# A mixture of experts in fp32: split fp32r products against plain fp32 on four column tiles

**Profile.** One profiled execution on the slowest core, in us unless ns is written; L12 is line 12 of the kernel. 1 busy time (PEld: TensorE's weight loads), 2 busy tenths in 40 slices (PEclk: granted clock), 3 DMA queues, 4 the chain that ended last, 5 costly groups with the idle time before them and its releaser, 6 DMA issues.

```text
span 1190.8 us, 17892 instructions
## 1 busy us (share of the span) xinstructions
PE 1164.2 (98%) x6681; PEld 1009.3 (85%) x6683; DVE 964.7 (81%) x966; ACT 784.8 (66%) x799; POOL 98.9 (8%) x153
## 2 busy tenths in 40 slices
PE   9999999999997999999999999999999999999997
PEld 8999999989965988888888888888888888888885
DVE  7765566586866389898899898898899889889997
ACT  6533355564474387687787777777787777778773
POOL 3050200000062004000000000000000000000210
PEclk9999999999999999999999999999999999999999
DMA  9979993443435569999999999999999999999981
GB/s 284 299 243 410 403 396 111 142 142 142 142 112 181 179 209 389 390 392 396 391 391 395 394 376 388 388 361 388 386 376 372 388 384 374 390 363 359 400 300 42
DMA packets 176184, 374.18 MB, mean 314 GB/s; under 512 B 6785, under 2 KB 46785, under 8 KB 176126
## 3 DMA queue, kind: packets, MB, share of 16 engines
q1 hardware_dynamic: 165342, 335.89, 77.7%
q0 software_dynamic: 10688, 37.50, 8.0%
q10 hardware_dynamic: 96, 0.02, 0.0%
HBM read 341.14 MB, written 32.25 MB: 314 GB/s over the span
## 4 chain that ended last, share of the span: by engine, by line
PE 83%; DVE 8%; issue 3%; ACT 3%; POOL 2%; DMA 0%; DVEq 0%; SPq 0%; ACTq 0%
PE P L687 80%; DVE w_lo L2102 2%; POOL regE L603 2%; ACT w_hi L1525 2%; PE P L1197 1%; DVE xl L2110 1%; DVE hT L2148 1%; PE P L1157 1%; DVE hTl L2153 1%; DMA regD<-in_x_prompt 0%; DVE w_lo L1812 0%; DVE regD L2117 0%; DVE w_lo L1755 0%; DVE regD L2205 0%; PE P L1099 0%
## 5 line engine op out<-in xcount | busy, mean ns | idle before, releaser
L2102 DVE TENSOR_TENSOR w_lo<-ring,w_hi 128x2048 fp32r<-128x2048 f32 x264 | 603.4, 2290 | 76.5 <-ACT w_hi L1525 75.7
L1525 ACT ACTIVATE w_hi<-ring 128x2048 fp32r<-128x2048 f32 x264 | 506.7, 1920 | 171.9 <-PE P L687 171.6
L687 PE MATMUL P<-w_hi,xh 128*128 128x512 f32 x704 | 278.9, 396 | 1.0 <-DVE xl L2110 0.7
L687 PE MATMUL P<-w_hi,xl 128*128 128x512 f32 x704 | 274.7, 390 | 0.0
L687 PE MATMUL P<-w_lo,xh 128*128 128x512 f32 x704 | 274.3, 390 | 0.0
L687 PE MATMUL P<-uh,w_hi 128*128 128x288 f32 x720 | 213.7, 297 | 0.5 <-issue 0.3
L687 PE MATMUL P<-uh,w_lo 128*128 128x288 f32 x656 | 193.0, 294 | 0.0
L687 PE MATMUL P<-ul,w_hi 128*128 128x288 f32 x592 | 174.5, 295 | 0.0
L687 PEld LDWEIGHTS P<-w_hi,xh 128*128 128x128 f32 x704 | 132.3, 188 | 28.5 <-DVE w_lo L2102 1.6
L687 PEld LDWEIGHTS P<-w_hi,xl 128*128 128x128 f32 x704 | 132.1, 188 | 28.2
L687 PEld LDWEIGHTS P<-w_lo,xh 128*128 128x128 f32 x704 | 132.4, 188 | 26.0
(11 more groups left out here) (345 smaller groups left out, 1198.5 us busy)
## 6 DMA issues: line engine op xcount, KB each, us to landing
ring<-in_w_moe_gu SPq DMA_DIRECT2D x160, 1024.0 KB, 8.2
ring<-in_w_moe_down SPq DMA_DIRECT2D x88, 1024.0 KB, 7.8
ring<-in_w_ffn_gu SPq DMA_DIRECT2D x22, 1024.0 KB, 12.3
ring<-in_w_moe_gu SPq DMA_DIRECT2D x32, 512.0 KB, 6.5
x_rows<-QS POOLq DMA_DIRECT2D x23, 512.0 KB, 13.1
ring<-in_w_ffn_down SPq DMA_DIRECT2D x4, 2816.0 KB, 31.5
y_rows<-QS POOLq DMA_DIRECT2D x19, 512.0 KB, 23.2
ring<-in_w_kvf SPq DMA_DIRECT2D x4, 2048.0 KB, 8.1
```

Source lines behind the costliest of these rows:

```text
L687: return pe.matmul(out, lhsT, rhs, start=start, stop=stop, **kw)
L1525: act.activation(w_hi[:, n % AHEAD, :], piece(n), ACT.Copy).then_inc(S("a_hi"), 1)
L2102: dve.tensor_tensor(w_lo[:, n % AHEAD, :], piece(n), w_hi[:, n % AHEAD, :].bitcast(F32), ALU.subtract)\
```

**Starting point.**

| | before |
|---|---|
| median of 3 runs | 1191.84 us (1190.73 to 1192.17) |
| the profiled execution | 1192.01 us, span 1190.8 us |
| PE busy | 1164.2 us (98%) |
| PEld busy | 1009.3 us (85%) |
| DVE busy | 964.7 us (81%) |
| ACT busy | 784.8 us (66%) |
| DMA, mean over the span | 314 GB/s |
| chain that ended last | PE 83%, DVE 8%, issue 3%, ACT 3%, POOL 2% |

**Task.**

```python
D_MODEL, D_FF, N_EXPERTS, TOP_K = 1024, 2816, 8, 2

def swiglu(x, w_gu, w_down):
    gate, up = jnp.split(x @ w_gu, 2, axis=-1)
    return (jax.nn.silu(gate) * up) @ w_down

def moe_swiglu(x, w_router, w_gu, w_down):
    logits = (x @ w_router).astype(jnp.float32)
    top_v, top_i = lax.top_k(logits, TOP_K)
    top_w = jax.nn.softmax(top_v, axis=-1)
    gates = jnp.sum(jax.nn.one_hot(top_i, N_EXPERTS, dtype=jnp.float32) * top_w[..., None], axis=-2)
    out = jnp.zeros(x.shape, jnp.float32)
    for e in range(N_EXPERTS):
        out = out + gates[..., e:e + 1] * swiglu(x, w_gu[e], w_down[e]).astype(jnp.float32)
    return out.astype(x.dtype)
```

**Modification.** The splits are gone. TensorE reads the pieces from the ring as plain fp32. CAP is 96, and the rows are three groups of 32. The array is used as four tiles of 128 rows x 32 columns, each with 32 tokens as its stationary operand. A product is made in three rounds of four matmuls: in round m, tiles 0 to 2 hold token groups 0 to 2 and take column chunk m of the weights, and tile 3 holds token group m and takes chunk 3. A piece of gate and up holds both halves of its columns and is loaded by two DMAs. ScalarE and VectorE keep SiLU, the product, the scaling of the rows and the copies out of PSUM. A slot of the ring is free once TensorE has used the piece.

The core of the diff:

```diff
 NE = 8
-CAP = 128
+CAP = 96
 PASSES = -(-TOK // CAP)
...
+        out += [("gu", u, q) for q in range(n // 128)]
+        if u:
+            out += [("down", u - 1, q) for q in range(UNITS[u - 1][1] // 256)]
...
+TILES = [[(j, j, m) for j in range(3)] + [(3, m, 3)] for m in range(3)]
...
+        x_e = regB[:, 0:KC * CAP].rearrange("p (c n) -> p c n", c=KC)
+        h_t = regC[:, 0:2 * 384].rearrange("p (i n) -> p i n", i=2)
...
             def load_expert(e, it):
...
-                        piece_split(sp, it, before)
+                        piece_used(sp, it, before)
...
             def x_turn(num):
                 pe.wait_ge(S("x_rows"), num * 16)
-                pe.wait_ge(S("e_xl"), num * 2)
                 for half in range(2):
                     for j in range(4):
                         c = 4 * half + j
-                        m = pe.transpose(P[4 + half][:, CAP * j:CAP * j + CAP], xg[:, 128 * c:128 * c + 128], ident[:, :])
+                        m = pe.transpose(P[G[0][1 + half]][:, CAP * j:CAP * j + CAP], xg[:, 128 * c:128 * c + 128], ident[0:CAP, 0:CAP])
                     m.then_inc(S("e_x"), 1)
             def expert(it, p, last):
-                def matmuls(n):
...
-                                m = products(P[(3, 6)[half]][:, :],
...
-                            m = products(P[0][:, :], three(xh[:, c, :], xl[:, c, :], hi[:, 512 * j:512 * j + 512],
...
+                def gate_up(n, u, q):
+                    w = UNITS[u][1] // 4
+                    ks = 256 // w
+                    piece_landed(pe, it, n)
+                    both = piece(n).rearrange("p (k h n) -> p k h n", k=ks, h=2)
+                    for i in range(ks):
+                        k = ks * q + i
+                        if u == 0 and k == 0:
+                            pe.wait_ge(S("e_xs"), it * 2 + 2)
+                        for m in range(3):
+                            for j, g, c in TILES[m]:
+                                a = mm(P[G[u % 2][m]][32 * j:32 * j + 32, 0:2 * w].rearrange("p (h n) -> p h n", h=2),
+                                       x_e[:, k, 32 * g:32 * g + 32], both[:, i, :, w * c:w * c + w], k == 0, k == KC - 1,
+                                       skip_group_check=True)
+                    a.then_inc(S("a_used"), 1)
+                def turned(u, f, g):
+                    if u == 0:
+                        return h_t[:, 0, CAP * f + 32 * g:CAP * f + 32 * g + 32]
+                    at = 128 * f + 32 * g if f < 3 else 128 * g + 96
+                    return h_t[:, u % 2, at:at + 32]
+                def down_round(n, u, f, m):
+                    w = piece(n).rearrange("p (c n) -> p c n", c=2)
+                    at = 256 * (m % 2)
+                    for j, g, c in TILES[m]:
+                        a = mm(P[Y[m // 2]][32 * j:32 * j + 32, at:at + 256], turned(u, f, g), w[:, f % 2, 256 * c:256 * c + 256],
+                               u == 0 and f == 0 and m != 1, u == len(UNITS) - 1 and f == 3, skip_group_check=True)
+                    return a
+                def down(n, u, q):
+                    piece_landed(pe, it, n)
+                    for f in (2 * q, 2 * q + 1):
+                        for m in range(3):
+                            a = down_round(n, u, f, m)
+                    a.then_inc(S("a_used"), 1)
...
+                def turn(u):
+                    pe.wait_ge(S("e_hm"), it * len(UNITS) + (HM + u + 1))
+                    to = P[G[u % 2][0]]
+                    if u == 0:
+                        for f in range(2):
+                            a = pe.transpose(to[:, CAP * f:CAP * f + CAP], hm0[:, 128 * f:128 * f + 128], ident[0:CAP, 0:CAP])
                     else:
...
-                            m = products(bank[:, 0:width], three(xh[:, c, :], xl[:, c, :], hi[:, width * j:width * j + width],
...
-                def ending():
...
-                            m = products(P[(3, 6)[half]][:, :],
...
+                        for m in range(3):
+                            a = pe.transpose(to[:, 128 * m:128 * m + 128], hm[:, m, :], ident[:, :])
+                    a.then_inc(S("e_t"), 1)
...
                 for n, (kind, u, q) in enumerate(PIECES):
...
+                    if kind == "gu":
+                        gate_up(n, u, q)
+                        if u and q == 1:
+                            turn(u - 1)
+                        if n == last_of("gu", 5) and not last:
+                            x_turn(it + 1)
+                        continue
+                    if q == 0:
+                        pe.wait_ge(S("e_ht"), it * len(UNITS) + (u + 1))
                         if u == 0:
                             pe.wait_ge(S("e_y"), it * 2 + 2 * (1 + y_before(p)))
...
+                    if last and u == 5:
                         if q == 0:
                             ending()
                     else:
...
+                        down(n, u, q)
+                    if (u, q) == (4, 0):
                         turn(5)
...
-            def high(it, n):
...
-                act.activation(w_hi[:, n % AHEAD, :], piece(n), ACT.Copy).then_inc(S("a_hi"), 1)
...
-            def rows_high(num, halves=(0, 1)):
...
-                        m = act.activation(xh[:, c, :], P[4 + half][:, CAP * (c % 4):CAP * (c % 4) + CAP], ACT.Copy,
...
+            def y_copy(it, p):
+                act.wait_ge(S("a_used"), it * NPIECE)
+                act.wait_ge(S("y_rows"), it * 32 + 32 * y_before(p))
+                act.activation(ytok[:, 0:512], P[Y[0]][:, :], ACT.Copy).then_inc(S("e_y"), 1)
+                act.activation(ytok[:, 512:768], P[Y[1]][:, 0:256], ACT.Copy).then_inc(S("e_y"), 1)
...
+            def expert(it, p, opening=False):
                 def silu(u):
...
+                    w = UNITS[u][1] // 4
+                    piece_used(act, it, last_of("gu", u))
                     act.wait_ge(S("e_hm"), it * len(UNITS) + (HM + u - 1))
-                    act.activation(sl[:, u % 2, 0:width], P[(0, 7)[u % 2]][:, 0:width], ACT.Silu).then_inc(S("e_silu"), 1)
...
+                    for m in range(3):
+                        a = act.activation(sl[:, u % 2, m, 0:w], P[G[u % 2][m]][:, 0:w], ACT.Silu)
+                    a.then_inc(S("e_silu"), 1)
+                def copy_turned(u):
+                    n = 2 * CAP if u == 0 else 384
+                    act.wait_ge(S("e_t"), it * len(UNITS) + (TURNED + u + 1))
+                    act.activation(h_t[:, u % 2, 0:n], P[G[u % 2][0]][:, 0:n], ACT.Copy).then_inc(S("e_ht"), 1)
+                if opening:
+                    act.wait_ge(S("h_tok"), 6)
+                    for t in range(3):
+                        scatter_rows(t)
+                    act.activation(ytok, htok[:, 0, 0:768], ACT.Copy).then_inc(S("e_y"), 1)
+                else:
+                    y_copy(it, p)
+                for u in range(len(UNITS)):
+                    silu(u)
+                    copy_turned(u)
...
-            def low(it, n):
...
-                dve.tensor_tensor(w_lo[:, n % AHEAD, :], piece(n), w_hi[:, n % AHEAD, :].bitcast(F32), ALU.subtract)\
...
-            def rows_low(num, halves=(0, 1)):
...
-                        m = dve.scalar_tensor_tensor(xl[:, c, :], P[4 + half][:, CAP * (c % 4):CAP * (c % 4) + CAP],
...
+            def scale_x(num):
+                for half in range(2):
+                    dve.wait_ge(S("e_x"), num * 2 + (half + 1))
+                    dve.tensor_tensor(x_e[:, 4 * half:4 * half + 4, :],
+                                      P[G[0][1 + half]][:, 0:4 * CAP].rearrange("p (c n) -> p c n", c=4),
+                                      g_ffn[:, 1, 4 * half:4 * half + 4].unsqueeze(2).to_broadcast([128, 4, CAP]), ALU.mult)\
+                       .then_inc(S("e_xs"), 1)
...
                 def product(u):
...
-                    dve.tensor_tensor(hm[:, 0:width], sl[:, u % 2, 0:width], up, ALU.mult).then_inc(S("e_hm"), 1)
...
-                def hidden_low(u):
...
+                    w = UNITS[u][1] // 4
+                    dve.wait_ge(S("e_silu"), it * len(UNITS) + (u + 1))
+                    dve.wait_ge(S("e_t"), it * len(UNITS) + (TURNED + u))
+                    for m in range(3):
+                        up = P[G[u % 2][m]][:, w:2 * w]
+                        if u:
+                            a = dve.tensor_tensor(hm[:, m, :], sl[:, u % 2, m, :], up, ALU.mult)
+                        else:
+                            dve.tensor_tensor(hm0[:, w * m:w * m + w], sl[0:CAP, 0, m, 0:w], up[0:CAP, :], ALU.mult)
+                            a = dve.tensor_tensor(hm0[32 * m:32 * m + 32, 3 * w:4 * w], sl[96:128, 0, m, 0:w], up[96:128, :], ALU.mult)
+                    a.then_inc(S("e_hm"), 1)
+                for u in range(len(UNITS)):
+                    product(u)
+                    if opening and u == 0:
...
+                if not last:
+                    scale_x(it + 1)
```

(163 more changed lines are left out.)

151 lines of the change are left out of this document (35 added, 116 removed).

**Estimate beforehand.** TensorE was taken to bound the kernel: eight experts at about 91 us instead of 93.8 save 22 us of 1,190, the last 21 us hardly changing, giving 1,170 us, between 1,150 and 1,198.

**Outcome.** Change in run time: +1.9%.

The changed kernel takes 1215.1 us (median of 3 runs, 1213.23 to 1216.22) against 1191.84 us: ratio 1.0194, 95% interval 1.0178 to 1.0209. It is 23 us slower, where 22 us less had been forecast.

What follows compares the result with a forecast made beforehand.

Steps and rivals of the forecast that it cites:

- TensorE sets the time: Expert loop before the change: TensorE busy 99.57 of 100 us, eight experts of 93.8 us making 750 of 1,190 us.
- The column tiles run side by side: Expert products: 396 x (213 + 5 to 13 ns) plus 25 transposes of about 0.11 us, 89 to 92 us an expert.
- So 8 x 2.8 = 22 us go.: Eight experts: each takes about 91 us of TensorE's work instead of 93.8, so the kernel loses 22 us.
- DMA lies just behind: Expert loads: 35.4 MB at 399 GB/s take 89 us, so faster TensorE could gain no more than about 40 us.
- The strongest way to the other side: Expert rounds cost 5% more, from DMA traffic or single-buffered turns: 96 us an expert, kernel about 1,208; slower overall 0.24.
- The second pass for an expert with more than 96 rows: An expert draws more than 96 rows (mean 72), so a second pass of eight experts adds over 600 us; much rarer.

**Why the prediction was wrong.**

The main cause: TensorE's loop over the experts grew to four times its code, from 852 to 3,410 matmul and weight load instructions, and no longer stayed where code is kept, so it was fetched anew at every turn. At each of six jumps back TensorE stood for 5.1 to 5.2 us, waiting for its own instructions. The granted clock fell to half in the gap or at its end, for 3.4 to 6.8 us, so that the next 94 matmuls took 4.1 to 5.3 us instead of 2.8; and in four of the six cases TensorE waited another 0.5 to 1.3 us for the next packet of code. With the eight experts written out instead of looped over, and nothing else changed, the kernel took 1176.35 us instead of 1215.1: 38.8 us for the six jumps, more than the 23 us by which the change lost.

Point by point:

- "TensorE sets the time"; the splits on ScalarE and VectorE do not. Right: VectorE and ScalarE went from 90 and 77 us in 100 to 6 and 7, and the time did not fall.
- The column tiles run side by side, and an expert is 89 to 92 us of TensorE's work. Right: from 700 to 800 us 1,745 instructions came in 94 us of busy time, 54 ns each with the narrow ones, and those of 256 columns took 56 ns, as four tiles side by side make them (213 / 4 = 53 ns, and the few ns that the forecast added). With the experts written out an expert took 92.1 to 92.8 us, 90.3 to 90.9 of them without its waits.
- "So 8 x 2.8 = 22 us go." This is the step that failed. It multiplied TensorE's work and gave the turn of the loop and the fetching of its code no term, and no reason for that. The kernel before did lose nothing there: writing out its loop changed 1191.7 us to 1191.05, within noise. But the forecast's own count held the warning, with 3,410 instructions for 852. The six turns cost 38.8 us.
- DMA lies just behind, 89 us an expert at 399 GB/s. It did not set the time, but it lay nearer than that: the 399 was of a 30 us window, and with the experts written out DMA moved 380 to 389 GB/s over windows of 100 us. TensorE still never waited for weights there: each piece from the twelfth on had landed at least 3.5 us before its first matmul.
- The forecast of 1,170 us is missed even with the experts written out, by 6 us. What stands there is 12.6 us in nine waits of 0.6 to 1.8 us for the next packet of code, which the straight code has as well. They are also why the six turns gave back 38.8 us and not the 48 that the gaps and what follows them add up to.
- The strongest way to the other side, a round 5% dearer, about 1,208 us. The time was near, the mechanism was not the one: a round cost what was counted. The second pass for an expert with more than 96 rows did not come.

What ties the gap to the length of the code, and not to plain fp32, to the handover or to weights:

- with two experts in a turn there were two gaps instead of six, of 5.2 and 5.3 us, and the kernel took 1192.44 us;
- with the weights' loads cut to strips (33 GB/s instead of 364) the six gaps stayed, at 2.3 to 2.7 us;
- with only one of the three rounds of every product made besides, so some 1,170 instructions between two jumps, the gaps and the packets of the instruction queue were gone;
- the kernel before, given three experts in a turn (some 2,560 instructions), fetched code in its second turn as in its first, 11 packets each, and stood 1.0 us at its one jump;
- every wait of TensorE in the experts, in the changed kernel and with them written out, ended 1.2 to 1.8 us behind a packet of the instruction queue, and none of the short ones fell where a piece of weights begins.

The Trainium skill, in Advanced Engine Details and Errata, section ISA Cache, gives TensorE 128 KB for its instructions, in lines of 16 KB or 256 instructions. By an estimate from these figures 2,048 instructions stay. The runs agree: with 852 and 1,170 instructions there are no packets in the loop's later turns, with 2,560 and 3,410 there are, and the whole changed kernel has 145 packets of 2.38 MB, 16.4 KB each. Two short waits in one expert lay 128 matmuls apart, 256 instructions with the weight loads. The runs do not place the limit more closely than between 1,170 and 2,560.

That the gap was 1.0 us in the loop of 220 ns matmuls, and 5.1 us in the loop of 55 ns ones, may come from the work already taken up, which lasts four times as long; no run isolated it.

**What to carry to other kernels.**

When a change trades long instructions for many short ones, count the instructions between two jumps back as well as the columns, and look for packets of the instruction queue in a steady window of a loop's second turn or a later one: none means that the loop stays, a steady trickle means that its jumps back can wait for code. The cure here was to write the loop out. Fewer turns helped in part. The code is fetched all the same, mostly ahead of time: 1.6 to 2.0 us of waiting an expert were left. And before a wait that the profile puts down to nothing is called a wait for data, look where it falls and when the data landed. Here it fell 94 matmuls into an expert, where no piece begins, and the weights had been lying ready for over 10 us.

**What the runs showed of the hardware.**

- A gap of 5.1 us at a jump costs more than itself: in one of them 5.2 us of nothing, 94 matmuls in 4.1 us that took 2.8 at full clock (40 instructions in 2.0 us at the 1.2 GHz level against 69 in 1.9 us at 2.4), and 1.3 us of waiting for the next packet of code. The whole came to 8.0 us where two such jumps were removed, and to 6.5 us where six were.
- The gap depends on the DMA traffic: 5.1 to 5.3 us beside 362 to 381 GB/s, 2.3 to 2.7 us beside 33 GB/s, though code is only 0.25 MB in 100 us.
- Four column tiles of 32, in plain fp32 with all 128 rows, ran side by side for 700 us under full DMA traffic: 56 ns an instruction of 256 columns, a weight load with each, against the 53 ns of four tiles that never pause.
- Code that runs straight on is fetched mostly ahead, 14 packets in 100 us with the experts written out, but not wholly: nine waits of 0.6 to 1.8 us, 12.6 us in all. Every one lies within the first 262 matmuls of an expert, of which the first 192 are the narrow ones, with less work to an instruction. With the 220 ns matmuls of the kernel before, also written out, TensorE had no wait above 0.4 us in the experts.
